# Attention maps that are not normalised before they meet the values

**Profiler page.** One profiled execution on the slowest core, in us unless ns is written; L12 is line 12 of the kernel. 1 busy time (PEld: TensorE's weight loads), 2 busy tenths in 40 slices (PEclk: granted clock), 3 DMA queues, 4 the chain that ended last, 5 costly groups with the idle time before them and its releaser, 6 DMA issues.

```text
span 1292.0 us, 17786 instructions
## 1 busy us (share of the span) xinstructions
PE 1243.1 (96%) x6342; PEld 1037.4 (80%) x6342; DVE 1020.8 (79%) x1175; ACT 830.5 (64%) x906; POOL 46.8 (4%) x57
## 2 busy tenths in 40 slices
PE   6989899999898998999999999999999999999997
PEld 6966688888797676888888888888888888888885
DVE  4885465555678747889989989989989989989986
ACT  5556455544543745777777777777777777777774
POOL 2000000000000002000000000000000000000000
PEclk9979899999999897999999999999999999999999
DMA  9600655555462029999999999999999999999961
GB/s 299 207 1 1 201 196 180 181 194 195 119 200 94 1 96 374 376 375 370 351 369 372 350 366 369 352 367 371 350 366 373 351 366 370 350 366 373 351 233 49
DMA packets 184739, 349.65 MB, mean 271 GB/s; under 512 B 15063, under 2 KB 72981, under 8 KB 184692
## 3 DMA queue, kind: packets, MB, share of 16 engines
q1 hardware_dynamic: 182428, 341.22, 74.7%
q0 software_dynamic: 2064, 7.27, 1.5%
q10 hardware_dynamic: 200, 0.54, 0.1%
HBM read 346.91 MB, written 2.10 MB: 270 GB/s over the span
## 4 chain that ended last, share of the span: by engine, by line
PE 93%; DVE 3%; ACT 1%; DMA 1%; issue 1%; SPq 0%; POOL 0%; POOLq 0%; DVEq 0%
PE bank L1477 24%; PE bank L1479 23%; PE bank L1478 23%; PE bank L1742 6%; PE bank L1743 3%; PE bank L1808 1%; PE bank L1558 1%; DVE cv L1118 1%; PE bank L1555 1%; PE bank L1627 1%; DMA raw_a<-in_w_gate_dense 1%; PE bank L1560 1%; PE bank L1487 1%; ACT hi_ring L682 1%; PE bank L1774 1%
## 5 line engine op out<-in xcount | busy, mean ns | idle before, releaser
L1012 DVE TENSOR_TENSOR lo_ring<-raw_m,hi_ring 128x2048 fp32r<-128x2048 f32 x168 | 382.9, 2288 | 51.6 <-ACT hi_ring L688 51.5
L688 ACT ACTIVATE hi_ring<-raw_m 128x2048 fp32r<-128x2048 f32 x168 | 322.2, 1918 | 84.0 <-PE bank L1479 84.0
L1477 PE MATMUL bank<-hi_ring,hT 128*128 128x512 f32 (+2 forms) x896 | 336.2, 375 | 0.0
L1479 PE MATMUL bank<-hi_ring,hT 128*128 128x512 f32 (+2 forms) x896 | 329.0, 367 | 0.0
L1478 PE MATMUL bank<-lo_ring,hT 128*128 128x512 f32 (+2 forms) x896 | 328.5, 367 | 0.0
L1012 DVE TENSOR_TENSOR lo_ring<-raw_a,hi_ring 128x2048 fp32r<-128x2048 f32 x96 | 219.1, 2290 | 30.9 <-ACT hi_ring L688 30.9
L688 ACT ACTIVATE hi_ring<-raw_a 128x2048 fp32r<-128x2048 f32 x96 | 183.5, 1919 | 52.6 <-PE bank L1479 52.6
L1477 PEld LDWEIGHTS bank<-hi_ring,hT 128*128 128x128 f32 x896 | 169.3, 189 | 29.0 <-DVE lo_ring L1012 2.4
L1007 DVE TENSOR_TENSOR lo_ring<-raw_a,hi_ring 128x2048 fp32r<-128x2048 f32 (+2 forms) x59 | 131.3, 2228 | 77.2 <-ACT hi_ring L682 77.2
L1479 PEld LDWEIGHTS bank<-hi_ring,hT 128*128 128x128 f32 x896 | 169.2, 189 | 28.3
L1478 PEld LDWEIGHTS bank<-lo_ring,hT 128*128 128x128 f32 x896 | 169.5, 189 | 26.5
(11 more groups left out here) (288 smaller groups left out, 1471.1 us busy)
## 6 DMA issues: line engine op xcount, KB each, us to landing
raw_m<-in_w_down_exp SPq DMA_DIRECT2D x80, 1024.0 KB, 5.8
raw_a<-in_w_up_exp SPq DMA_DIRECT2D x48, 1024.0 KB, 6.0
raw_m<-in_w_gate_exp SPq DMA_DIRECT2D x48, 1024.0 KB, 5.6
raw_a<-in_w_gate_exp SPq DMA_DIRECT2D x40, 1024.0 KB, 5.7
raw_m<-in_w_up_exp SPq DMA_DIRECT2D x40, 1024.0 KB, 6.6
raw_a<-in_w_in SPq DMA_DIRECT2D x12, 1024.0 KB, 6.8
raw_a<-in_w_gate_dense SPq DMA_DIRECT2D x11, 1024.0 KB, 5.3
raw_a<-in_w_up_dense SPq DMA_DIRECT2D x11, 1024.0 KB, 5.5
```

The source lines that it names most:

```text
L688: A(hi_of(NA + j), t, ACT.Copy).then_inc(hi_ready, 1)
L1012: V.tensor_tensor(lo_of(NA + j), expert_slot(i, j)[0], hi_of(NA + j).bitcast(F32), ALU.subtract).then_inc(lo_ready, 1)
L1477: M(o, lh, rh, start=start, stop=False)
L1479: return M(o, ll, rh, start=False, stop=stop)
```

**Starting point.**

| | before |
|---|---|
| median of 3 runs | 1291.13 us (1289.16 to 1294.21) |
| the profiled execution: its own time, its span | 1294.05 us, 1292.0 us |
| TensorE matmul busy (PE) | 1243.1 us, 96% |
| TensorE weight load busy (PEld) | 1037.4 us, 80% |
| VectorE busy (DVE) | 1020.8 us, 79% |
| ScalarE busy (ACT) | 830.5 us, 64% |
| GpSimd busy (POOL) | 46.8 us, 4% |
| the chain that ended last: PE, DVE, ACT | 93%, 3%, 1% |

**Computes.**

```python
def rms_norm(x, g, eps=RMS_EPS):
    y = xf * lax.rsqrt(jnp.mean(xf * xf, axis=-1, keepdims=True) + eps)
    return y * g
...
# MLA, for every block of 128 queries
p = jax.nn.softmax(causal_block_scores(q, k, start, scale), axis=-1)
outs.append(jnp.einsum('bhqk,bhkd->bhqd', p, v[:, :, :end]))
...
# differential attention, for every block of 128 queries
p1 = jax.nn.softmax(causal_block_scores(q1, k1, start, scale, slopes), axis=-1)
p2 = jax.nn.softmax(causal_block_scores(q2, k2, start, scale, slopes), axis=-1)
a = p1 - lam * p2
outs.append(jnp.einsum('bhqk,bhkd->bhqd', a, v[:, :, :end]))
...
o = rms_norm(o, diff_subln, LN_EPS) * (1.0 - lam_init)
...
x = x + jnp.concatenate([y_conv, y_mla, y_diff], axis=-1) @ w_out
```

**Modification.** The division of the maps is left out. A differential head is combined as first map plus (minus lambda times the ratio of the sums) times second map, and goes on without its factor. GpSimd scales the first map's row sum by the root of 64 times epsilon and squares it over 64 columns, and TensorE adds these rows, transposed by two matmuls with the identity, to the sum of squares on which the norm of the pair works. For an MLA head two matmuls with ones make the row sums in the layout of the output, in the second half of the output bank; VectorE takes their reciprocal and multiplies the output with it into a new tile, from which ScalarE and VectorE make the two parts of the projection's operand. The copies of transposed maps from PSUM go to ScalarE for the differential heads and to VectorE for the MLA heads, which is the other way round than before. Constants, tiles and semaphores that this needs are left out of the diff below.

```diff
...
@@ -587,6 +592,8 @@
             nc.gpsimd.memset(half_neg[:], -0.5).then_inc(const_set, 1)
             nc.gpsimd.memset(eps_rms[:], RMS_EPS).then_inc(const_set, 1)
             nc.gpsimd.memset(eps_ln[:], LN_EPS).then_inc(const_set, 1)
+            nc.gpsimd.memset(half_ones[:].rearrange("p (h d) -> p h d", h=3)[:, 0:3:2, :], 1.0).then_inc(const_set, 1)
+            nc.gpsimd.memset(half_ones[:, MV:2 * MV], 0.0).then_inc(const_set, 1)
 
             def zeros():
 
...
@@ -625,6 +632,17 @@
                 if l == LAYERS - 1:
                     pool.wait_ge(mid_mm, MID * l + 6)
                     pool.dma_start(g_bc[:], a["ffn_norm"][l:l + 1, :].broadcast_to([P, D])).then_inc(gfin_in, 16)
+                pool.wait_ge(piece_used, in_done(l, NIN - 1))
+                for h in range(HEADS):
+                    pool.wait_ge(exp_done, UNITS * l + 2 * h + 1)
+                    nc.gpsimd.tensor_scalar(sum_eps[:, h, :], row_sum[:, 2 * h, :], (DV * LN_EPS) ** 0.5, None, ALU.mult
+                                            ).then_inc(sum_scaled, 1)
+                    pool.wait_ge(sum_scaled, HEADS * l + h + 1)
+                    if 3 * l + h // 2 >= 2:
+                        pool.wait_ge(o_ss_mm, 3 * l + h // 2 - 1)
+                    wide = sum_eps[:, h, :].unsqueeze(2).broadcast_to([P, TT, DV])
+                    nc.gpsimd.tensor_tensor(sum_bc[:, h // 2 % 2, :, h % 2, :], wide, wide, ALU.mult
+                                            ).then_inc(sum_rows, 1)
                 norm_pow(2 * l + 1)
 
             pool.wait_ge(gfin_in, 16)
...
@@ -745,22 +763,17 @@
                         if i == 0 and SLOTS * l + k >= 3:
                             act.wait_ge(pt_mm, SLOTS * l + k - 2)
                         e = e_sb[:, k % 3, i, :]
+                        sums = [row_sum[:, u, b:b + 1] if k < HEADS else None for b in range(2)]
                         A(e[:, 0:P], s_sb[:, u % 3, 0:P], ACT.Exp, scale=-1.0, bias=neg_max[:, u, 0:1],
-                          accum_out=row_sum[:, u, 0:1])
+                          accum_out=sums[0])
                         A(e[:, P:3 * P], s_sb[:, u % 3, P:3 * P], ACT.Exp, scale=-1.0, bias=neg_max[:, u, 1:2],
-                          accum_out=row_sum[:, u, 1:2]).then_inc(exp_done, 1)
+                          accum_out=sums[1]).then_inc(exp_done, 1)
 
                 def copy_transposed(k):
                     act.wait_ge(pt_mm, SLOTS * l + k + 1)
                     if SLOTS * l + k >= 2:
                         act.wait_ge(pv_mm, SLOTS * l + k - 1)
-                    A(pt_sb[:, k % 2, :], bank[T_BANK[k % 2]][:, 0:3 * P], ACT.Copy).then_inc(pt_mla, 1)
-
-                def scale(k):
-                    act.wait_ge(comb_done, HEADS * l + k + 1)
-                    u, e = units_of(k)[0], e_sb[:, k % 3, 0, :]
-                    A(e[:, 0:P], e[:, 0:P], ACT.Copy, scale=coef[:, u, 0:1])
-                    A(e[:, P:3 * P], e[:, P:3 * P], ACT.Copy, scale=coef[:, u, 1:2]).then_inc(scaled_diff, 1)
+                    A(pt_sb[:, k % 2, :], bank[T_BANK[k % 2]][:, 0:3 * P], ACT.Copy).then_inc(pt_diff, 1)
 
                 for p in range(NIN):
                     act.wait_ge(piece_used, in_done(l, p))
...
@@ -839,7 +852,6 @@
                         mid_inc(A(k_nope[:, 2, :], bank[2][:, 0:T], ACT.Copy))
                     if p == 7:
                         exponentials(0)
-                scale(0)
                 for k in range(SLOTS + 3):
                     if 1 <= k < SLOTS:
                         exponentials(k)
...
@@ -853,7 +865,7 @@
                         act.wait_ge(o_ss_mm, 3 * l + j + 1)
                         if 3 * l + j > 0:
                             act.wait_ge(o_normed, 3 * l + j)
-                        A(o_rs, bank[O_BANK[j % 2]][:, T:2 * T], ACT.Ln, scale=1.0 / DV, bias=eps_ln[:]
+                        A(o_rs, bank[O_BANK[j % 2]][:, T:2 * T], ACT.Ln, scale=1.0 / DV
                           ).then_inc(o_ln, 1)
                         act.wait_ge(o_ln, 3 * l + j + 1)
                         A(o_rs, o_rs, ACT.Exp, scale=-0.5).then_inc(o_rs_done, 1)
...
@@ -864,12 +876,10 @@
 
                     j = (k - 4) // 2
                     if k % 2 == 0 and 3 <= j < 6:
-                        act.wait_ge(pv_mm, SLOTS * l + 2 * j + 2)
-                        A(hT_hi[:, 2 + 5 - j, :], bank[O_BANK[j % 2]][:, 0:T], ACT.Copy).then_inc(cat_hi["mla"], 1)
-                    if HEADS <= k - 2 < SLOTS:
+                        act.wait_ge(mla_normed, 3 * l + j - 2)
+                        A(hT_hi[:, 2 + 5 - j, :], o_mla[:], ACT.Copy).then_inc(cat_hi["mla"], 1)
+                    if 0 <= k - 2 < HEADS:
                         copy_transposed(k - 2)
-                    if 2 <= k <= HEADS:
-                        scale(k - 1)
 
                     if k == 13:
                         mid(MID_PW - 1)
...
@@ -1183,17 +1193,9 @@
 
                     us = units_of(k)
                     dve.wait_ge(exp_done, UNITS * l + us[-1] + 1)
-                    if k >= HEADS:
-                        coefs(V.reciprocal(coef[:, us[0]], row_sum[:, us[0]]))
-                        dve.wait_ge(coef_ready, cr[0])
-                        e = e_sb[:, k % 3, 0, :]
-                        V.tensor_scalar(e[:, 0:P], e[:, 0:P], coef[:, us[0], 0:1], None, ALU.mult)
-                        V.tensor_scalar(e[:, P:3 * P], e[:, P:3 * P], coef[:, us[0], 1:2], None, ALU.mult
-                                        ).then_inc(scaled_mla, 1)
-                        return
-                    coefs(V.reciprocal(coef[:, us[0]:us[1] + 1], row_sum[:, us[0]:us[1] + 1]))
+                    coefs(V.reciprocal(ratio[:, k], row_sum[:, us[1]]))
                     dve.wait_ge(coef_ready, cr[0])
-                    coefs(V.scalar_tensor_tensor(ratio[:, k], coef[:, us[1]], neg_lam[:, l:l + 1], row_sum[:, us[0]],
+                    coefs(V.scalar_tensor_tensor(ratio[:, k], row_sum[:, us[0]], neg_lam[:, l:l + 1], ratio[:, k],
                                                  ALU.mult, ALU.mult))
                     dve.wait_ge(coef_ready, cr[0])
                     e = e_sb[:, k % 3]
...
@@ -1226,12 +1228,11 @@
                 for k in range(SLOTS + 3):
                     if 1 <= k < SLOTS:
                         maxima(k)
-                    if 0 <= k - 2 < HEADS:
+                    if HEADS <= k - 2 < SLOTS:
                         dve.wait_ge(pt_mm, SLOTS * l + k - 1)
-                        if SLOTS * l + k - 2 >= 2:
-                            dve.wait_ge(pv_mm, SLOTS * l + k - 3)
-                        V.tensor_copy(pt_sb[:, k % 2, :], bank[T_BANK[k % 2]][:, 0:3 * P]).then_inc(pt_diff, 1)
-                    if 2 <= k <= SLOTS:
+                        dve.wait_ge(pv_mm, SLOTS * l + k - 3)
+                        V.tensor_copy(pt_sb[:, k % 2, :], bank[T_BANK[k % 2]][:, 0:3 * P]).then_inc(pt_mla, 1)
+                    if 2 <= k <= HEADS:
                         combine(k - 1)
 
                     j = (k - 7) // 2
...
@@ -1249,9 +1250,21 @@
 
                     j = (k - 4) // 2
                     if k % 2 == 0 and 3 <= j < 6:
+                        dve.wait_ge(pv_mm, SLOTS * l + 2 * j + 2)
+                        if j == 3:
+                            dve.wait_ge(o_normed, 3 * l + 3)
+                        else:
+                            dve.wait_ge(mla_normed, 3 * l + j - 3)
+                        V.reciprocal(o_rs, bank[O_BANK[j % 2]][:, T:2 * T]).then_inc(mla_recip, 1)
+                        dve.wait_ge(mla_recip, 3 * l + j - 2)
+                        if 3 * l + j > 3:
+                            dve.wait_ge(cat_lo["mla"], 3 * l + j - 3)
+                        V.tensor_tensor(o_mla[:], bank[O_BANK[j % 2]][:, 0:T], o_rs, ALU.mult).then_inc(mla_normed, 1)
+                    j = (k - 5) // 2 if k % 2 else (k - 4) // 2
+                    if k in (11, 13, 14):
                         dve.wait_ge(cat_hi["mla"], 3 * l + j - 2)
-                        V.tensor_tensor(hT_lo[:, 2 + 5 - j, :], bank[O_BANK[j % 2]][:, 0:T],
-                                        hT_hi[:, 2 + 5 - j, :].bitcast(F32), ALU.subtract).then_inc(cat_lo["mla"], 1)
+                        V.tensor_tensor(hT_lo[:, 2 + 5 - j, :], o_mla[:], hT_hi[:, 2 + 5 - j, :].bitcast(F32),
+                                        ALU.subtract).then_inc(cat_lo["mla"], 1)
                     if k == 13:
                         for c in range(2):
                             dve.wait_ge(cat_hi["conv"], 2 * l + 2)
...
@@ -1617,7 +1630,10 @@
                         pe.wait_ge(mla, HEADS * l + k - HEADS + 1)
 
                 def transposes(k):
-                    wait_slot(scaled_diff, scaled_mla, k)
+                    if k < HEADS:
+                        pe.wait_ge(comb_done, HEADS * l + k + 1)
+                    else:
+                        pe.wait_ge(exp_done, UNITS * l + units_of(k)[0] + 1)
                     if k == 0:
```

(31 more changed lines are left out.)

**Predicted.** The prediction took TensorE to set the pace in the attention slots: 5.0 us added in layer 0 plus 5.2 in layer 1, less 2.6 of waits given back, made 7.6 us more, 1298.7 us, range 1294.5 to 1302.5.

**Outcome.** The kernel now needs 1.0% more time.

The kernel became slower: 1303.81 us (median of 5 runs, 1302.85 to 1306.61) against 1291.13 us, 12.7 us more. The ratio is 1.0100 with a 95% interval of 1.0085 to 1.0114, that is 11.0 to 14.7 us.

A forecast was written before the change was run, and what follows sets the result against it.

The forecast's parts named there:

- The main cause: Attention slots: TensorE, without slack, gets 0.65 us per MLA head and 0.44 per differential pair, 5.0 and 5.2 us by layer.
- The step that failed first: Attention slots of each layer: TensorE's 1.3 us wait for ScalarE's copy of a transposed map goes entirely, 2.6 us back.
- The second: Attention slots: new reciprocals, products and GpSimd's squares are ready in time by the engines' slack, so no cost was added.
- A third step: Layer 0: only five MLA heads count, 3.25 us; the pointwise convolution that releases the next loads precedes the sixth.
- one pair there with 0.88 us: Layer 0's slots: one differential pair's two added matmuls fall at half clock, about 0.88 us in place of 0.44.
- The other side: Before both layers' slots: VectorE's maxima precede convolution taps, ending the 4.6 us wait; 1289.5 us; chance of faster 0.03.

**Why the prediction was right in its direction and wrong in its size.**

The forecast was 1298.7 us, 7.6 us slower, in a range of 1294.5 to 1302.5. Measured were 1303.81 us, 12.7 slower and above the range.

**The main cause was named: work moved onto the engine that had no slack.** TensorE was busy for 43.2 of the 44.5 us of layer 1's attention slots, and the change gave it 0.65 us for each MLA head and 0.44 us for each differential pair at full clock; the trace after has these lengths. With the matmuls with ones alone added, the kernel before went from 1291.8 to 1297.4 us. Without the matmuls that add the row sums, the changed kernel took 1300.5 in place of 1303.8 us. These two make 8.9 of the 12.7 us. What was taken from ScalarE and VectorE, the scaling of the maps, brought next to nothing, since neither set the pace: with both kinds of matmuls and the reciprocal away, the stretch of layer 1 takes 68.8 us against 69.0 before. That kernel as a whole took 1293.8 us against 1290.7; executions at the highest granted clock agree (1290.4 and 1290.05 us), and where the rest comes from is open. The Trainium skill, in "FP8 and Floating Point Precision", section TensorE Precision Notes, says that a matmul in true fp32 makes four passes through the array; the trace comes close, with 0.43 us for 256 columns in fp32 and 0.23 us for 512 in the reduced form of the output projection, 3.7 times as long for a column.

**The step that failed first: "VectorE copies that map right after its maxima in the new order, so I give back all of it, 2.6 us".** The forecast took it that TensorE's wait of 1.3 us in each layer, for the copy of a transposed map, would go altogether. It fell from 1.25 to 0.65 us, and 0.16 us came up behind it, so 0.9 us came back in all, 1.7 less than forecast. About 0.6 us of the wait could not come back: in that slot TensorE has no scores left to make between its transposes and the values, so it waits for the copy itself. With the reciprocal replaced by a short operation the wait was still 0.6 us, with VectorE idle for 1.19 us before the copy, until the transposes were there. Either of two things brings the wait down so far: VectorE's copy in the new order (0.7 us with both kinds of matmuls and the reciprocal away), or the matmuls with ones, which TensorE makes meanwhile (0.6 us with them alone added to the kernel before, where ScalarE makes the copy). Neither went below.

**The second: "The new reciprocals, products and GpSimd's squares are, by the engines' slack, ready in time".** GpSimd's squares are: no wait of TensorE for them shows. The reciprocal that VectorE takes of the MLA heads' row sums is not. It takes 1.76 us, four times the 0.42 us of the product of the same shape, and slack as a share of busy time says nothing of where in an engine's order an operation stands. In the tail of each layer ScalarE waits for reciprocal and product of the last pair before it splits the last weights of the output projection, and TensorE stands for 1.4 us. With ScalarE's split moved ahead of that copy the wait was gone and the tail of layer 1 1.8 us shorter, 0.25 us of it by a higher granted clock; with the reciprocal replaced the kernel took 1300.7 in place of 1303.8 us, 3.1 us.

**A third step is open: the sixth MLA head of layer 0 was left out, as covered by the loads of the dense weights.** From the pointwise convolution to the first dense matmul the layer took 27.5 us before and 27.4 after, so in these two executions neither this head nor the new 1.4 us made it longer. But before, the chain there went through a load of 8.05 us; after, it goes through this head, the reciprocal and the 1.4 us. Where that load took 6.3 us, in the kernel before with the ones alone added, the same stretch took 25.7 us. So the cover depends on the load of the execution, and the change may cost more there in others; how much, no run tells.

**What the sum makes of it.** In layer 1, six heads at 0.65 us and three pairs at 0.44 make 5.2 us, as forecast; 0.44 us of waits came back in place of 1.3, and 1.4 us were new: 6.2 of the 6.7 us that this layer grew by. In layer 0 the slots should have grown by 3.7 us by the forecast, and grew by 2.0 in the profiled executions, by an estimate 4.3 at the clock of layer 1. The forecast had charged one pair there with 0.88 us, at the lower clock; in the trace after, all six pairs took 0.44 or 0.45 us, so the forecast came 0.4 us nearer by luck, through a cost that did not arise. One at a time, the matmuls with ones 5.6, those that add the row sums 3.3 and the reciprocal 3.1 us make 12.0 of the 12.7, as differences of medians (for the ones the 95% interval is 5.2 to 8.8 us). Of the 5.1 us by which the forecast fell short, the 1.7 us of wait that stayed and the 1.4 us behind the reciprocal in layer 1 are accounted for. The other 2.0 us stay open: about 0.9 us stood in the profiled execution already before the first slot, and 0.6 us came behind the router; these were not followed.

**The other side** that the prediction named, maxima that come ahead of the convolution taps and end a 4.6 us wait, did not happen: that wait is 4.7 us after the change.

**What to carry to other kernels.**

Before work moves from one engine to another, see which of them is busy without a break in that stage, and price the added work there at full length, less the old waits that it fills; saved work on engines with slack is worth only the waits that end with it. A wait that is to be given back has to be taken apart first: what of it is the producer's queue, and what is the operation itself, for which the consumer has nothing else to do. And a slow operation counts by its place in the order of each engine that stands behind it: here a reciprocal of 1.76 us on VectorE held back ScalarE, which had an unrelated split of weights queued behind its copy.

**What the runs showed of the hardware that was not expected.**

A reciprocal on VectorE over 128 by 256 took 1.76 us, a product over the same shape 0.42 us. The Trainium skill, in "VectorE: DVE Perf Modes", section First, the fixed hardware budget, says that the reciprocal runs as an iterated divide, repeated 8 times; the trace agrees in that it is much slower than the product, but the ratio measured here is 4.2.

The same kernel can get TensorE's upper clock at different moments: in one execution of the kernel before, the same work of the slots took 46.8 us in layer 0, at a mean granted clock of 0.82, and 44.5 us in layer 1, at 0.87. That hid 2.3 of the 12.7 us when the two traces were laid side by side.
